# Building the token sums of a Winograd up-projection on GpSimd from the split activations, instead of from PSUM

**Profile.** How to read it: one execution, slowest core, us unless ns; L and a number is a source line. 1 busy time by engine, 2 the same in 40 slices (tenths; PEclk the granted TensorE clock), 3 DMA queues, 4 the chain that set the end, 5 groups by cost and what they waited for, 6 DMA issues and landing times. The chain is left out here.

```text
span 1491.3 us, 21899 instructions
## 1 busy us (share of the span) xinstructions
PE 1364.7 (92%) x8208; PEld 677.1 (45%) x8208; DVE 958.5 (64%) x1793; ACT 540.7 (36%) x862; POOL 423.5 (28%) x425
## 2 busy tenths in 40 slices
PE   2699999979999889799999799999999999999986
PEld 1455555545555434345443344444444444444432
DVE  8566766737566647686755697148971488616766
ACT  3312221237566631033223554026540355304522
POOL 6301100134243303324322433103430143301236
PEclk9999999989999888999999899999999999999998
DMA  7101111037578748451003222012220122101202
GB/s 234 43 29 44 40 32 33 11 85 137 110 160 154 141 104 248 156 191 29 8 1 104 61 67 71 0 43 83 61 70 0 43 85 85 43 0 57 71 15 106
DMA packets 183734, 114.04 MB, mean 76 GB/s; under 512 B 83551, under 2 KB 168495, under 8 KB 183367
## 3 DMA queue, kind: packets, MB, share of 16 engines
q1 hardware_dynamic: 183631, 112.65, 28.5%
HBM read 83.77 MB, written 10.15 MB: 63 GB/s over the span
## 5 line engine op out<-in xcount | busy, mean ns | idle before, releaser
L1848 PE MATMUL PS<-all_MT,all_WS 128*128 128x512 f16 x1056 | 241.3, 382 | 17.6 <-ACT ffn_UC L2068 17.6
L1907 PE MATMUL PS<-ffn_WD,ffn_HG 128*128 128x512 f16 x1032 | 223.9, 379 | 1.8 <-DVE all_HRES L2269 1.8
L1848 PE MATMUL PS<-all_HT,all_WS 128*128 128x512 f16 x792 | 187.2, 382 | 2.8 <-PEq L1415 2.8
L477 PE MATMUL PS<-all_WS,all_HT 128*128 128x512 f16 x768 | 172.7, 382 | 4.8 <-SPq L431 4.8
L1848 PEld LDWEIGHTS PS<-all_MT,all_WS 128*128 128x128 f16 x1056 | 102.9, 100 | 141.8 <-ACT ffn_UC L2068 24.0
L1907 PEld LDWEIGHTS PS<-ffn_WD,ffn_HG 128*128 128x128 f16 x1032 | 100.8, 98 | 124.7 <-DVE all_HRES L2269 2.3
L838 PE MATMUL PS<-all_WS,all_HT 128*128 128x384 f16 x768 | 132.7, 331 | 2.7 <-SPq L731 2.7
L2170 DVE SCALAR_TENSOR_TENSOR ffn_C<-ffn_UC,all_CWS,ffn_C 128x511 f32<-128x511 f32 (+1 forms) x132 | 110.4, 836 | 32.4 <-ACT ffn_C L2037 27.9
L2126 POOL TENSOR_TENSOR ffn_HG<-ffn_C,ffn_HG 128x1032 f16<-128x1032 f32 x22 | 62.3, 2830 | 203.8 <-ACT ffn_HG L2011 203.8
L1848 PEld LDWEIGHTS PS<-all_HT,all_WS 128*128 128x128 f16 x792 | 75.9, 98 | 96.1 <-issue 7.5
L477 PEld LDWEIGHTS PS<-all_WS,all_HT 128*128 128x128 f16 x768 | 75.6, 99 | 90.3 <-SPq L431 5.2
(11 more groups left out here) (268 smaller groups left out, 2224.4 us busy)
## 6 DMA issues: line engine op xcount, KB each, us to landing
all_WS<-in_w_down SPq DMA_DIRECT2D x22, 512.0 KB, 3.3
ffn_F<-in_w_up SPq DMA_DIRECT2D x21, 512.0 KB, 4.0
ffn_F<-in_w_up SPq DMA_DIRECT2D x42, 256.0 KB, 4.7
all_STG<-in_w_in SPq DMA_DIRECT2D x32, 256.0 KB, 3.4
all_STG<-in_w_in SPq DMA_DIRECT2D x32, 192.0 KB, 3.1
samples_KC<-in_cache_k_win SPq DMA_DIRECT2D x24, 256.0 KB, 3.6
all_HRES<-in_x_prompt SPq DMA_DIRECT2D x8, 512.0 KB, 8.5
out<-attention_QKV SPq DMA_DIRECT2D x64, 64.0 KB, 1.6
```

Of the source, the lines that this page charges most:

```text
L477: mm = nc.tensor.matmul(Z(p, s)[:n], HT[:, a, k, s * P:s * P + n], WS[:, slot, b, k, :], start=(k == 0 and (a, b) == (0, 0)), stop=(k == K ...
L1848: mm = nc.tensor.matmul(out, UW[:, u, a, s, k], rhs(b, k), start=(start and k == ks[0] and (a, b) == (0, 0)), stop=(stop and k == ks[-1] a ...
L1907: mm = nc.tensor.matmul(db[:, half], HG[:, a, l, t * P:(t + 1) * P], WD[:, b, l, half * 512:(half + 1) * 512], start=(l == 0 and (a, b) == ...
```

**Starting point.**

- time, median of three: 1492.91 us (1488.51 to 1493.16)
- the profiled execution: 1493.16 us, span 1491.3 us, granted PE clock 0.97
- busy share PE / DVE / ACT / POOL: 92% / 64% / 36% / 28%
- mixer: first turn of a tile to the end of its last `add`: 659.9 to 790.0 us
- `ffn`: its first matmul: 790.3 us
- 760 to 780 us (mixer): PE / DVE / ACT / POOL busy: 20.0 / 9.5 / 4.4 / 4.8 us
- twelve 128x512 matmuls at full clock (at 839.5 us): 2.75 us
- `ffn`, chunk 0: second snapshot (L2068) starts: 800.15 us
- `ffn`, chunk 0: matmuls that wait for it start: 801.04 us

**Task.**

```python
def channel_and_embed(h, mix, p, prefix, ln1_g, ln1_b, w_up, conv_w, conv_b, w_down,
                      w_ple_gate, w_ple_proj, ln2_g, ln2_b):
    h1 = layer_norm(ALPHA * h + mix, ln1_g, ln1_b)
    f, conv_state = conv_ffn(h1, prefix, w_up, conv_w, conv_b, w_down)   # begins with h1 @ w_up
    e = jax.nn.sigmoid(h1 @ w_ple_gate) * (p @ w_ple_proj)
    return layer_norm(ALPHA * h1 + f + e, ln2_g, ln2_b), conv_state
```

**Patch.** The saved tiles and the four sums are no longer taken from `TB`. POOL adds the high and the low part of `HT` (`whole`): for tiles 0 to 3 into `SAVE`, for tiles 4 to 7 into a new use `RS` of the buffer of the weight sums. It then does all four differences of a tile. With that go the waits of `turn` on `saved` and `t_diff`, ACT's `save` and DVE's `diff`. ACT's `t_high` and DVE's `t_low` stand later in their programs, `t_low` behind `add`. POOL does the power of the next tile (`deviation`) ahead of this tile's `h1`. In `ffn` the split of chunk 1's weight sums stands earlier on ACT and DVE in chunk 0, and PE waits for both weight splits once, at the start of a chunk.

```diff
--- before.py
+++ after.py
@@ -1401,6 +1401,7 @@
             UP = STG[:, 0:2].rearrange("p a (s k n) -> p (a s) k n", s=2, n=P)
...
             TF = SPARE[:, 1]
+            RS = SPARE[:, 0, 0:2].rearrange("p s n -> p (s n)")
             SAVE = (STG[:, 4], STG[:, 5], STG[:, 2], STG[:, 3])
...
@@ -1447,9 +1448,6 @@
                         pe.wait_ge(h1_ready, BASE + t + 1)
...
                             pe.wait_ge(lo_ready, BASE + t)
-                            pe.wait_ge(saved, BASE + min(t, HALF))
-                        if t > HALF:
-                            pe.wait_ge(t_diff, BASE + t - HALF)
                         for k in range(KD):
...
@@ -1563,11 +1561,6 @@
                         act.wait_ge(parts_done, BASE + count)
...
-                    def save(t):
-                        act.wait_ge(wlo, BASE + SAVE_AFTER[t])
-                        act.wait_ge(lo_ready, BASE + t + 1)
-                        nc.scalar.activation(SAVE[t], TB.rearrange("p b n -> p (b n)"), ACT.Copy, scale=S_ACT).then_inc(saved, 1)
-
                     def t_high(t):
...
@@ -1576,15 +1569,12 @@
                         split(c)
...
                     high(0)
-                    save(0)
                     high_p(0)
...
                             high(t + 1)
-                        if t + 1 < HALF:
-                            save(t + 1)
                         if t == 1:
...
@@ -1594,24 +1584,50 @@
                         if t == 2:
...
                             nc.scalar.activation(UW[:, 0, 0, 3:7], US, ACT.Copy, scale=S_W).then_inc(up_hi, 1)
-                        if HALF <= t + 1 < NT:
-                            t_high(t + 1)
+                        if HALF < t:
+                            t_high(t - 1)
                         if t == NT - 1:
...
                     count_from_base(pool, 2)
+                    def whole(dst, t):
+                        pool.wait_ge(lo_ready, BASE + t + 1)
+                        return nc.gpsimd.tensor_tensor(dst.rearrange("p (k n) -> p k n", n=P), HT[:, 0, :, t * P:(t + 1) * P],
+                                                       HT[:, 1, :, t * P:(t + 1) * P], ALU.add)
+
+                    def save(t):
+                        pool.wait_ge(wlo, BASE + SAVE_AFTER[t])
+                        whole(SAVE[t], t).then_inc(saved, 1)
+
                     def diff(t):
-                        pool.wait_ge(t_diff, BASE + t - HALF + 1)
-                        nc.gpsimd.tensor_tensor(TF[:, 2], TF[:, 1], SAVE[t - HALF][:, 0:512], ALU.subtract)
-                        nc.gpsimd.tensor_tensor(TF[:, 3], SAVE[t - HALF][:, 512:D], TF[:, 1], ALU.subtract).then_inc(t_ready, 1)
-
-                    pool.wait_ge(ln_in, BASE + 32)
-                    for t in range(NT + 1):
+                        u = t - HALF
+                        if u:
+                            pool.wait_ge(t_lo, BASE + u)
+                        else:
+                            pool.wait_ge(up_taken, BASE + 1)
+                        whole(RS, t).then_inc(t_half, 1)
+                        pool.wait_ge(saved, BASE + HALF)
+                        pool.wait_ge(t_half, BASE + 2 * u + 1)
+                        nc.gpsimd.tensor_tensor(TF[:, 2], RS[:, 512:D], RS[:, 0:512], ALU.subtract).then_inc(t_half, 1)
+                        nc.gpsimd.tensor_tensor(TF[:, 0], RS[:, 0:512], SAVE[u][:, 0:512], ALU.subtract)
+                        pool.wait_ge(t_half, BASE + 2 * u + 2)
+                        nc.gpsimd.tensor_tensor(TF[:, 1], TF[:, 2], SAVE[u][:, 0:512], ALU.add).then_inc(t_diff, 1)
+                        pool.wait_ge(t_diff, BASE + u + 1)
+                        nc.gpsimd.tensor_tensor(TF[:, 3], SAVE[u][:, 512:D], TF[:, 1], ALU.subtract).then_inc(t_ready, 1)
+
+                    def deviation(t):
                         n, u = rows(t), t % 2
...
                         nc.gpsimd.tensor_tensor(RSTD[:n, u:u + 1], VE[:n, u:u + 1], EPSC[:n, 0:1], ALU.pow).then_inc(rstd_ready, 1)
+
+                    pool.wait_ge(ln_in, BASE + 32)
+                    deviation(0)
+                    for t in range(NT + 1):
+                        n, u = rows(t), t % 2
+                        if t < NT:
+                            deviation(t + 1)
                         pool.wait_ge(gained, BASE + t + 1)
...
@@ -1622,6 +1638,8 @@
                             nc.gpsimd.tensor_tensor(US[:, 1], US[:, 0], UP[:, 0], ALU.subtract).then_inc(up_chain, 1)
...
                             nc.gpsimd.tensor_tensor(US[:, 3], UP[:, 1], US[:, 1], ALU.subtract).then_inc(up_sums, 1)
+                        if 0 < t <= HALF:
+                            save(t - 1)
                         if t > HALF:
...
@@ -1665,15 +1683,6 @@
                         dve.wait_ge(hi_ready, BASE + t + 1)
...
                                                        S_ACT, HT[:, 0, :, t * P:t * P + n], ALU.mult, ALU.subtract).then_inc(lo_ready, 1)
-
-                    def diff(t):
-                        dve.wait_ge(saved, BASE + HALF)
-                        if t > HALF:
-                            dve.wait_ge(t_lo, BASE + t - HALF)
-                        nc.vector.scalar_tensor_tensor(TF[:, 0], TB[:, 0], S_ACT, SAVE[t - HALF][:, 0:512], ALU.mult,
-                                                       ALU.subtract).then_inc(t_half, 1)
-                        dve.wait_ge(t_half, BASE + t - HALF + 1)
-                        nc.vector.scalar_tensor_tensor(TF[:, 1], TB[:, 1], S_ACT, TF[:, 0], ALU.mult, ALU.subtract).then_inc(t_diff, 1)
...
@@ -1716,12 +1725,8 @@
                     split(9)
...
                     for t in range(NT + 1):
-                        if HALF <= t < NT:
-                            t_low(t)
                         if t < NT:
                             low(t + 1)
-                        if HALF <= t + 1 < NT:
-                            diff(t + 1)
                         if t + 3 <= NT:
...
@@ -1731,7 +1736,8 @@
                             nc.vector.scalar_tensor_tensor(UW[:, 0, 1, 0:3], UP[:, 0:3], S_W, UW[:, 0, 0, 0:3], ALU.mult, ALU.subtract)
...
                             dve.wait_ge(up_hi, BASE + 2)
-                            nc.vector.scalar_tensor_tensor(UW[:, 0, 1, 3:7], US, S_W, UW[:, 0, 0, 3:7], ALU.mult, ALU.subtract)
+                            nc.vector.scalar_tensor_tensor(UW[:, 0, 1, 3:7], US, S_W, UW[:, 0, 0, 3:7], ALU.mult,
+                                                           ALU.subtract).then_inc(up_taken, 1)
                         if t == NT - 1:
...
@@ -1747,6 +1753,8 @@
                         if t < NT:
...
                         add(t)
+                        if HALF < t:
+                            t_low(t - 1)
...
@@ -1866,14 +1874,12 @@
                     def up(c):
...
                         if c:
-                            pe.wait_ge(uw_lo, 2 * c - 1)
+                            pe.wait_ge(uw_lo, 2 * c)
                         if c >= 2:
...
                         part_product(X(c), u, A11, lambda b, k: HT[:, b, k, 0:HS]).then_inc(p1, 1)
-                        if c:
-                            pe.wait_ge(uw_lo, 2 * c)
                         if c >= 2:
...
@@ -2058,7 +2064,6 @@
                             down_high(c)
...
                             up_high(c + 1, False)
-                        if c and c + 1 < NCH:
                             up_high(c + 1, True)
...
@@ -2072,8 +2077,6 @@
                         nc.scalar.activation(UC3[:, 2], X(c), ACT.Copy).then_inc(snap_d, 1)
...
                         nc.scalar.activation(ZP[:], PS[:, 6, 0:2 * P], ACT.Copy).then_inc(zp_ready, 1)
-                        if c == 0:
-                            up_high(1, True)
                         tap_a(c, 0)
...
@@ -2222,14 +2225,12 @@
                             up_low(c + 1, False)
...
                             gate_product(c - 1)
-                        if c and c + 1 < NCH:
+                        if c + 1 < NCH:
                             up_low(c + 1, True)
...
                         nc.vector.tensor_tensor(UC3[:, 0], UC3[:, 0], W(c), ALU.add).then_inc(c11_done, 1)
-                        if c == 0:
-                            up_low(1, True)
                         taps_a(c)
...
```

More of the change, by code:

```diff
@@ L1389, in build @@
              e_ready, row_ready, up_in, up_hi, parts_done, pp_ready, hts_ready, up_chain, up_sums, saved, t_half, t_diff,
-             t_ready, t_hi, t_lo, d_half, d_ready, d_hi) = sems(
+             t_ready, t_hi, t_lo, d_half, d_ready, d_hi, up_taken) = sems(
                 "ln_in whi wlo mixed r_ready stats aggr var_ready rstd_ready xn_ready gained "
@@ L1393, in build @@
                     "e_ready row_ready up_in up_hi parts_done pp_ready hts_ready up_chain up_sums saved t_half t_diff "
-                    "t_ready t_hi t_lo d_half d_ready d_hi")
+                    "t_ready t_hi t_lo d_half d_ready d_hi up_taken")
             w_in_s = sems(" ".join(f"w_in_s{c}" for c in range(SLOTS)))
```

**Effect.** The kernel now needs 3.0% more time.

| | before | changed |
|---|---|---|
| time, median of four | 1492.69 us | 1536.86 us (1531.14 to 1540.23) |
| ratio to before, 95% interval | | 1.0299 [1.0262, 1.0336] |
| profiled execution, its span | 1493.16 us, 1491.3 us | 1530.20 us, 1528.4 us |
| mixer stage in the trace, its first DVE instruction to the first DMA issue of `ffn` | 156.3 us (634.02 to 790.28) | 206.3 us (627.77 to 834.04) |
| `ffn` stage in the trace | 701.0 us | 694.4 us |

The change costs 44 us. In the two traces the mixer stage is 50.0 us longer, the feed-forward stage 6.7 us shorter, and the stages ahead, which the change doesn't touch, happened to be 6.2 us shorter (in the eight traces of this document they end between 627.0 and 634.0 us). POOL has 24.3 us more work, and PE has the same work as before: what grew is its idle time.

A forecast was written before the change was run, and what follows sets the result against it. PE was taken to set the pace where the change acts. Waits at tiles 7 and 8, stage end, half clock, less removed waits: 15 + 14.6 + 9.5 + 5 - 5 = 39 us, so 1532 us, range 1520 to 1542.

The forecast's parts named there:

- the ring: Mixer stage, ahead of turns of tiles 7 and 8: PE idles through `add`, `t_low`, `diff`, `h1`; 15 and 14.6 us.
- The buffer as the link that closes the ring: POOL in the mixer stage: `diff(5)` waits for `t_low(4)`, behind `add(5)`, which needs `embed(5)`; `turn(8)` waits likewise for `diff(6)`.
- The longer end of the stage: Mixer stage's end: `diff(7)` follows `t_low(6)` behind `add(7)`; 16.4 us behind the last full embed, not 6.9: 9.5 us more.
- The half clock behind the two stalls: PE after the waits at tiles 7 and 8: twelve matmuls take 5.30 us, not 2.75; 2.5 us for each stall.
- The gain from removed waits: PE between turns: waits of 1.6 us on `saved` and 2.2 on late `h1` go, with one clock drop: about 5 us.
- The feed-forward part: `ffn`: new PE wait of 7 us in chunk 0, chunk 1's 9.15 us wait shrinks as much: zero, within 3 us.

**Why the prediction was right in its main line, and where it missed.**

The time came out at 1536.9 us, 2.99% over the kernel before (interval 2.62% to 3.36%), where 1532 us was forecast.

**The main cause is a ring of waits through one buffer.** POOL's `h1` of tiles 7 and 8, which PE waits for, stands behind the four differences of tiles 5 and 6. In the changed kernel those wait for the buffer that DVE frees (`t_low`), and DVE does that only after adding back the product that PE has just ended, because the splits `t_high` and `t_low` were moved behind it. In the changed kernel's trace PE stood idle 14.96 and 14.45 us for it. Beside the runs that follow, the kernel before took 1488.7 us, so the changed one counts as 1533.2 there (1.0299 times as much). With only those two `h1` moved ahead of the differences, the kernel took 1501.0 us, 32 us less than the changed kernel, at the same work on POOL. With the power of tile 2 moved as well it took 1491.9 us, 0.24% over the kernel before. The added work (24.3 us more of POOL in all) costs little by its amount: both these kernels do all of it, and POOL was busy for 76.5 of the 206.3 us of the stage. That putting the splits back to their old places would open the ring too follows from this account, but was not run.

**The ring, 15 + 14.6 us forecast: right, but for one word.** The prediction had PE idle ahead of tiles 7 and 8 while DVE adds back and frees the buffer and POOL takes the differences and then `h1`. 14.96 and 14.45 us were measured. `add`, `t_low`, `diff` and `h1` follow each other with hardly a gap, at the durations of the old trace. The prediction said that `h1` of tile 7 "now" stands behind the differences of tile 5. It stood there before as well, where they had ended by 738.6 us and POOL began `h1` at 748.97; new is only what they wait for. The first sum over f16 inputs took 2.12 us where 2.34 was taken from an operation on float32.

The Trainium skill says (TensorE: Matmul & The Clock Gate, Architectural detail) that the queues of VectorE, ScalarE and GpSimd are strict FIFO. The trace agrees: POOL held `h1` of tile 7, whose input was there at 745.1, until 764.51.

**The buffer as the link that closes the ring (`diff` waits for `t_low`): right.** With a second buffer for the sums of tile 6 and POOL's order as changed the kernel took 1508.0 us, where the changed one counts as 1532.5 (1.0299 times the 1488.1 of the kernel before beside it), the wait ahead of tile 8 was gone, and PE waited 5.2 us and not 13.1 ahead of the next stage.

**The longer end of the stage, 9.5 us forecast: right within a us.** The prediction added up `add`, `t_low`, `diff`, `t_high` and `t_low` behind the last full product. PE's wait ahead of the next stage went from 2.8 to 13.1 us, 10.3 more. The excess of 0.8 us is one difference, which took 2.06 us and not 1.26 while DVE did its last `add`.

**The half clock behind the two stalls, 5 us forecast: right.** The forecast took 2.5 us for each from twelve matmuls behind a wait in the kernel before. From the turn to the end of the 48 products behind it tile 7 took 14.1 us and tile 8 13.4 us, where 11.2 and 11.1 us are what they take at full clock: 2.9 + 2.3 = 5.2 us.

**The gain from removed waits, 5 us, with the wait ahead of tile 1 gone: wrong at tile 1, and the sum was short by 11 us.** The prediction had PE turn tile 1 without a wait, as ACT's copy no longer stood in the way. It didn't follow the other move in POOL's program, which put the power of tile t + 1 ahead of `h1` of tile t. For tile 1 that power needs the variance of tile 2, which DVE reaches late, behind the splits of the weights. PE waited 8.6 us there, and the products behind ran 2.7 us longer at the lower clock, 11.3 us in all. With that one power put back behind `h1` of tile 1 the kernel took 1521.5 us, 11.7 us less than the changed kernel. Not every power could be put back like that: the power of tile 7 in its old place would stand behind `diff(5)`, which waits for `t_low(4)`, which DVE does behind the normalisation of tile 7, which needs that power. That circle, and the same one for tile 8, was read off the program and not tried.

**The feed-forward part, zero within 3 us forecast: probably a gain of some us that it missed.** Alone on the kernel before it took 1485.4 us beside 1488.7, ratio 0.9983 [0.9961, 1.0005]. A new wait of 7.8 us in chunk 0 stood against one that fell from 9.15 to 1.1 us, as forecast. The interval allows zero. But the stage lasts 694.4 to 697.0 us in all seven traces with this part and 701.0 us in the one without it. The changed kernel's traced stage is 6.7 us shorter, and this made up for part of the missed 11 us: 29.4 + 10.3 + 5.2 + 11.3 less the 5.3 us that went (waits of 1.6 and 2.0 us, 1.7 us of half clock) makes 50.9 us for the mixer stage, 50.0 were measured, and the shorter second stage leaves 43.3, beside 44.2 in the medians. How much of the 6.7 us is the change and how much one trace against another stays open. That 1532 us came so near the mark is in part luck: two misses, 11 us too little at tile 1 and some us too much in the feed-forward stage, went against each other.

**What to carry to other kernels.**

When work moves to an engine that is mostly idle, its busy time says little; read its program from top to bottom and ask of each instruction that the busiest engine waits for what now stands in front of it, and what that in turn waits for. An instruction can keep its place and still come late, when what stands in front of it gets a new wait. Where the chain comes back to the busiest engine's own last work, its whole length is idle time. Here moving two instructions opened it, and a second buffer did so at tile 8 and at the end. Do this for the first and the last tiles by themselves: there the neighbouring instructions are others than in the middle, and both the miss here (tile 1) and the loss that was forecast (tiles 7 and 8, and the end) sat there.

**What the runs showed of the hardware.**

The cost of a stall in PE's clock hardly grew with its length: behind waits of 8.6, 14.5 and 15.0 us the turn and the 48 products after it took 2.7, 2.3 and 2.9 us longer than at full clock (the 2.3 us are those of tile 8, whose turn has only 8 rows), and behind the wait of 2.0 us in the kernel before already 1.7 us. In the stretch from 766 to 772 us, behind the longest of them, the granted clock was 0.50, the lower level of 1.2 GHz; from 804 to 820 us it was 1.00 (windows of the changed kernel; columns: stretch, its length, busy us and instructions of PE, PEld, DVE, ACT, POOL, granted clock, DMA share, GB/s):

```profile
766.00:772.00 6.00, 5.11 (x16) 2.91 (x17) 2.01 (x3) 1.02 (x1) 0.84 (x1) 0.50 0.00 0
...
804.00:820.00 16.00, 16.00 (x96) 6.43 (x95) 3.50 (x4) 4.30 (x5) 0.00 (x0) 1.00 0.00 1
```

A POOL addition or subtraction over 512 float32 columns took 1.26 us beside an idle DVE and 2.78 us when it began behind a DVE instruction with two inputs in SBUF. The Trainium skill (SBUF — State Buffer, Who interferes with whom) says that such a DVE instruction contends with a GpSimd instruction that reads SBUF. The trace agrees (845.00, next to DVE's 2.64 us from 844.01 on). The POOL operation ahead of it, begun at 843.77 and so before DVE's, took 1.27 us, and there DVE's paid: it took 2.64 us, where the same instruction took 1.75 us at 869.38, with POOL idle. In the rings ahead of tiles 7 and 8, where DVE was idle, all differences ran at 1.26 us:

```profile
843.77 1.27 POOL L2121 TENSOR_TENSOR ffn_F<-ffn_F 128x512 f32<-128x512 f32 x1
844.01 2.64 DVE L2162 SCALAR_TENSOR_TENSOR all_WS<-ffn_F,all_WS 128x1536 f16<-128x1536 f32 x1 [2.67 <-ACT all_WS L2006]
845.00 2.78 POOL L2123 TENSOR_TENSOR ffn_F<-ffn_F 128x512 f32<-128x512 f32 x1
...
869.38 1.75 DVE L2162 SCALAR_TENSOR_TENSOR all_WS<-ffn_F,all_WS 128x1536 f16<-128x1536 f32 x1
```
